# The experts' up matrices in two transfers, with a second wait inside the up product

## What was changed

The up matrices of an expert arrive in two transfers of 1 MB, contraction chunks 0 to 3 and 4 to 7, each with a semaphore of its own. The up product waits for the first before it starts, as before, and for the second ahead of its fifth chunk.

```diff
+        up_rest_in = [sem(f"up_rest_in{q}") for q in range(BUFS)]
...
                 def load_up(e, q):
-                    sp.dma_start(expert_w[:, q * EXPERT:q * EXPERT + UP], experts_in[e, :, 0:UP]).then_inc(up_in[q], 16)
+                    sp.dma_start(expert_w[:, q * EXPERT:q * EXPERT + UP // 2], experts_in[e, :, 0:UP // 2])\
+                        .then_inc(up_in[q], 16)
+                    sp.dma_start(expert_w[:, q * EXPERT + UP // 2:q * EXPERT + UP], experts_in[e, :, UP // 2:UP])\
+                        .then_inc(up_rest_in[q], 16)
...
                         sp.sem_inc(up_in[q], 16)
+                        sp.sem_inc(up_rest_in[q], 16)
                         sp.sem_inc(down_in[q], 16)
...
-            def up_full_block(i, w):
+            def up_full_block(i, w, q, loads):
                 pe.wait_ge(xT_ready, i + 1)
                 pe.wait_ge(hid_ready, i)
                 for k in range(KC):
+                    if k == KC // 2:
+                        pe.wait_ge(up_rest_in[q], loads * 16 + 16)
                     ins = pe.matmul(psD, xT[:, k * P:(k + 1) * P], w[:, 2 * DE * k:2 * DE * k + 2 * DE],
                                     start=(k == 0), stop=(k == KC - 1))
                 ins.then_inc(up_full, 1)
...
-            def up_half_block(i, w):
+            def up_half_block(i, w, q, loads):
...
                 for k in range(KC):
+                    if k == KC // 2:
+                        pe.wait_ge(up_rest_in[q], loads * 16 + 16)
                     for j in range(2):
...
-                            up_full_block(i, w)
+                            up_full_block(i, w, q, loads)
                         with pe.Else():
-                            up_half_block(i, w)
+                            up_half_block(i, w, q, loads)
...
-                    up_full_block(first, expert_buffer(0))
+                    up_full_block(first, expert_buffer(0), 0, L * (E // BUFS))
                 with pe.Else():
-                    up_half_block(first, expert_buffer(0))
+                    up_half_block(first, expert_buffer(0), 0, L * (E // BUFS))
```

## The computation

```python
def _moe(h, w_router, b_router, w1, w3, w2):
    ...                                  # best group of 4, then the top 2 experts in it; gates
    a = jnp.einsum('bld,edf->blef', h, w1)
    g = jnp.einsum('bld,edf->blef', h, w3)
    hid = jax.nn.silu(a) * g * gates[..., None]
    return jnp.einsum('blef,efd->bld', hid, w2)
```

## Baseline

| | before |
|---|---|
| median time of 3 runs | 929.68 us |
| time of the profiled execution | 925.57 us |
| its span | 923.9 us |
| TensorE busy (PE) | 738.1 us, 80% |
| up product, full blocks (L705) | 72.3 us, 160 matmul records, 16 a block |
| up product, half blocks (L714) | 74.4 us, 576 matmul records, 32 a block |
| up transfers (L425) | 22 of 2048 KB, median 14.6 us to landing |
| down transfers (L428) | 22 of 1024 KB, median 11.5 us to landing |
| TensorE in 345 to 440 us | busy 90.15 of 95.00 us, granted clock 1.00, DMA share 0.80 |

### Profiler output for the unedited kernel

How to read it: one execution, slowest core, us unless ns; L and a number is a source line. 1 busy time by engine, 2 the same in 40 slices (tenths; PEclk the granted TensorE clock), 3 DMA queues, 4 the chain that set the end, 5 groups by cost and what they waited for, 6 DMA issues and landing times.

```text
span 923.9 us, 13456 instructions
## 1 busy us (share of the span) xinstructions
PE 738.1 (80%) x4038; PEld 467.3 (51%) x4039; DVE 318.3 (34%) x757; ACT 216.4 (23%) x508; POOL 110.3 (12%) x162
## 2 busy tenths in 40 slices
PE   4899999877983799999149999987799349899810
PEld 1685565545862454545038655555488225445400
DVE  0203203553597300010282221245628761000137
ACT  0421011554011122322124001055500112122310
POOL 0420100000001111113243000000000111011030
PEclk9899999999997799999759999999999669999955
DMA  9992496597066998796492423329421389952141
GB/s 375 407 311 112 155 400 233 208 382 313 8 228 251 383 419 310 270 428 230 150 365 105 177 91 110 130 78 390 194 92 46 121 358 418 424 198 98 47 160 68
DMA packets 38036, 213.45 MB, mean 231 GB/s; under 512 B 7025, under 2 KB 7617, under 8 KB 21073
## 3 DMA queue, kind: packets, MB, share of 16 engines
q1 hardware_dynamic: 19152, 157.39, 43.0%
q0 software_dynamic: 12352, 40.99, 12.2%
q10 hardware_dynamic: 6464, 14.23, 4.3%
HBM read 194.70 MB, written 27.33 MB: 240 GB/s over the span
## 4 chain that ended last, share of the span: by engine, by line
PE 67%; DVE 13%; issue 7%; DMA 6%; ACT 2%; POOL 2%; ACTq 1%; SPq 0%; DVEq 0%; POOLq 0%
PE psum L552 20%; PE psum L705 8%; PE psum L549 7%; PE psum L639 6%; PE psum L714 6%; PE psum L731 4%; PE psum L503 3%; PE psum L742 3%; PE psum L684 3%; PE psum L487 3%; DMA big<-in_weights 2%; DMA v_sb<-h_rows,gcol 1%; POOL shared L1836 1%; PE psum L571 1%; DVE stats L1220 1%
## 5 line engine op out<-in xcount | busy, mean ns | idle before, releaser
L552 PE MATMUL psum<-big 128*128 128x384 f32 x576 | 186.8, 486 | 0.0
L552 PEld LDWEIGHTS psum<-big 128*128 128x128 f32 x576 | 109.1, 190 | 74.8
L1656 DVE SCALAR_TENSOR_TENSOR shared<-shared,psum 128x256 f32<-128x256 f32 x28 | 11.8, 421 | 227.5 <-ACT shared L1141 227.5
L639 PE MATMUL psum<-big 128*128 128x256 f32 x384 | 83.4, 379 | 1.6 <-ACT big L1070 1.6
L639 PEld LDWEIGHTS psum<-big 128*128 128x128 f32 x384 | 72.8, 190 | 11.8 <-issue 2.0
L714 PE MATMUL psum<-big,shared 128*64 128x256 f32 x576 | 74.4, 416 | 3.8 <-ACT shared L1130 2.2
L705 PE MATMUL psum<-big,shared 128*128 128x512 f32 x160 | 72.3, 606 | 0.7 <-issue 0.4
L549 PE MATMUL psum<-big 128*128 128x256 f32 x288 | 66.4, 392 | 1.2 <-ACT big L953 1.2
L549 PEld LDWEIGHTS psum<-big 128*128 128x128 f32 x288 | 56.3, 197 | 10.0 <-ACT big L953 2.0
L714 PEld LDWEIGHTS psum<-big,shared 128*64 128x64 f32 x576 | 45.9, 150 | 27.9 <-issue 9.9
L487 PE MATMUL psum<-const,big 128*128 128x128 f32 x104 | 20.0, 316 | 40.9 <-ACT big L946 28.7
(11 more groups left out here) (262 smaller groups left out, 850.6 us busy)
## 6 DMA issues: line engine op xcount, KB each, us to landing
big<-in_weights SPq DMA_DIRECT2D x80, 1024.0 KB, 7.1
big<-in_experts SPq DMA_DIRECT2D x22, 2048.0 KB, 14.6
big<-in_experts SPq DMA_DIRECT2D x22, 1024.0 KB, 11.5
moe_rows<-ln_b POOLq DMA_DIRECT2D x3, 3584.0 KB, 26.7
moe_rows<-shared ACTq DMA_DIRECT2D x10, 512.0 KB, 3.1
moe_rows<-shared ACTq DMA_DIRECT2D x36, 128.0 KB, 7.0
ln_b<-in_ln POOLq DMA_DIRECT2D x4, 1024.0 KB, 7.8
gate_b<-mod_rows POOLq DMA_DIRECT2D x4, 1024.0 KB, 7.6
```

What stands on the lines that cost most here:

```text
L552: ins = pe.matmul(bank(name)[:, 0:T], w[piece][:, k, part * P:(part + 1) * P], hT[:, k, :], start=(k == 0), stop=(k == KC - 1))
L639: ins = pe.matmul(out, mix[:, k, t * P:(t + 1) * P], w[:, k, :], start=(k == 0), stop=(k == KC - 1), skip_group_check=True)
```

## A guess before measuring

TensorE was taken to set the expert stage's pace. About 0 us removed and 0 to 1.4 us added by second waits, likeliest sum 929.7 + 0.4, gave 930.1 us, with a range of 928.0 to 933.2.

## Timing with the edit

Faster: a run takes 0.53% less time than it did.

The change makes the kernel faster: 924.31 us median of 10 runs (921.66 to 926.32) against 929.55 us before (926.09 to 931.37), a ratio of 0.9947 with a 95% interval of 0.993 to 0.9964. The profiled execution took 922.19 us with a span of 920.5 us, against 925.57 and 923.9 us before.

The account below looks back on a forecast made before the run.

Parts of the forecast that it names:

- TensorE waits for no up matrix: Expert stage, both layers: every up matrix lands before TensorE needs it; slowest at 782.2 us, previous down product until 785.67.
- the second wait costs 0 to 0.05 us in each up product: Middle of each of 28 up products: the wait hides behind queued work, 0 to 1.4 us in all.
- The 0.2 us for each of 28 products: Strongest slower case: the gap ahead of a product is paid again mid-product, 5.6 us in all, giving 935.3 us.
- What is removed from the path is therefore about 0 us: Expert stage: the split gains only where TensorE waits for an up matrix, and no such place was found.
- the same bytes: SyncE's weight transfers: one more to issue per expert, about 0.55 us each on idle SyncE, with bytes unchanged.
- TensorE's pace from 345 to 440 us: Layer one's expert stage: TensorE sets the pace, busy 90.15 of 95 us.
- A gather that lands a little earlier: One of two ways to a faster kernel, 1 or 2 us; chance 0.10 of faster by over 0.2%.
- a smaller issue gap because the code lies elsewhere: Other way to a faster kernel: code placement shrinks an issue gap, 1 or 2 us; chance 0.10 of faster overall.
- The idle time called issue: Idle time in front of L722, 6.2 us in layer two: recurs at the expert loop's turn, begins only after up landings.

## Looking back

### Why the prediction was wrong

It foresaw 930.1 us, no change, in a range of 928.0 to 933.2. The change took 924.31 us, where the kernel before took 929.55.

The main cause: the edit (the up matrices of each expert in two transfers, and a second wait inside the up product) halves the length of the rows in which the up matrices travel, from 16 to 8 KB in a partition, and the gathers of token rows, which share the same 16 DMA engines from another queue, then wait about half as long for each of their turns: the 128 rows of the gather that was late ran over 6.95 us before and 4.38 after. With 8 KB rows in a single transfer, no second wait and no earlier start, the kernel took 924.93 us beside 927.19 before on the same chip, a ratio of 0.9966 (0.9951 to 0.9981); the change itself, beside its own runs of before on another chip, had 0.9964 (0.9946 to 0.9982).

Point by point:

- That TensorE waits for no up matrix was right. The slowest one landed at 782.2 us and was needed from 788.74; nor did the split alone need the second wait to be faster (925.40 against 927.15 us).
- That the second wait costs 0 to 0.05 us in each up product was right within what the runs resolve: put into the kernel alone it gave 927.08 us against 927.19, ratio 1.0005 (0.9994 to 1.0017), so at most 0.06 us each. The 0.2 us for each of 28 products, which was the way to a slower kernel, did not come.
- "What is removed from the path is therefore about 0 us", with "the same bytes". This step failed: 3.2 us came off in layer two's expert stage. It asked only who waits for the thing that was split, and took its measure of TensorE's pace from 345 to 440 us, where the DMA share was 0.80; around the loss it was 1.00 to 1.05. The chain of waits before had a gather from 770.62 to 782.57 us on it, at the time when the engines were full of weights. That transfer shares the engines with the one that was changed, and how long it waits depends on the length of the other's rows, not on their bytes: beside 16 KB rows it landed in 11.9 and 12.1 us in two traces, beside 8 KB in 9.1 to 10.9 in four, beside 4 KB in 8.2.
- A gather that lands a little earlier, or a smaller issue gap because the code lies elsewhere, "could bring 1 or 2 us": all that is faster had 10 chances in 100. The first was the mechanism, named in passing with too small a size, and the issue gap did shrink, but behind the gather and not by the place of the code. The wait for the gather was only 0.33 us before. But behind it came an idle gap of 2.43 us where the same turn of the loop has 1.36 us after the change, and behind that gap TensorE's granted clock fell to the lower of its two levels (1.2 in place of 2.4 GHz) for part of an up product, mean 0.80 in place of 1.00, which took 8.80 us for 7.10. That is 0.4 + 1.1 + 1.7 = 3.2 us. The three came together in both traces with 16 KB rows and in none of the five with shorter rows.
- The idle time called issue was set aside because it "recurs where the loop over four experts turns". It does, but with 2.47, 2.43 and 1.30 us at the three turns of layer two. The first stays at 2.47 to 2.59 us in all seven traces, and in all of them TensorE had idled 1.2 to 2.0 us shortly before it; only the second shrank with the rows.

That the late gather sets the length of this gap is shown by its timing: in the four traces with the longest gaps (1.44 to 2.45 us), two with 16 KB and two with 8 KB rows, the work behind the gap starts 5.53 to 5.61 us after the gather's landing. What fills these 5.5 us is only argued: TensorE's sequencer, held at the transposes until the gather lands, has less of a lead into the branches of the loop's turn. No run took that apart. That the slower clock belongs to the longer gap is read from the traces alone: gaps of 2.43 and 2.45 us went with a product of 8.80 us, gaps of 1.34 to 1.78 us with one of 7.10 or 7.11.

What stays open is the last part of the size. The traces give 2.9 us in layer two (151.7 to 148.8, means over the traces with 16 and 8 KB rows) and nothing that shows in layer one (164.5 and 164.6). On the two other chips the four kernels with shorter rows gained 0.25 to 0.36%, 2.3 to 3.3 us, which agrees. On the first chip the medians differ by 5.2 us, with an interval from 3.3 to 6.5 us (0.36 to 0.7%). The profiles also differ by steps of 2 to 4 us outside the expert stages, some in products that start after an idle time: the first projection of layer two took 10.21 us in the profile of before and 10.18 after, both at a mean granted clock of 0.70, and 8.63 us at 0.83 in a second profile of the changed kernel. Runs of one kernel spread over some 4 to 9 us, of which such steps are likely a part, and no run shows whether the change moves how often they come.

### What to carry to other kernels

Before a transfer is recut, ask who else uses the DMA engines at that time. A small transfer with many short rows, such as a gather of tokens, got its turns between the rows of the big one here, so long rows in the big transfer made the small one late even though the big one was early. Look in the chain of waits for such small transfers, and price a short wait of TensorE together with the gap and the clock behind it. A transfer that lands a microsecond early can still cost, so look at its landing and not only at the wait. And keep a recut on all 128 partitions: cut along the free dimension, not by partitions.

### What was not expected of the hardware

- A weights row of 16, 8 or 4 KB held its DMA engine 611, 309 or 159 ns, and the 128 rows of a 4 KB-row gather beside them ran over 6.9, 4.1 to 4.4 and 3.2 us: about one weights row for each of its 8 rows on an engine.
- A late gather cost 3.2 us though TensorE's wait for it was only 0.33 us: most came through a gap of 2.43 us in place of 1.36 and a granted clock of 0.80 in place of 1.00 over the next up product.
- A gather that landed 0.7 us before TensorE needed it still left a gap of 1.78 us where 1.34 to 1.36 was the least.
- The up matrices in two transfers of 64 partitions each moved at 216 GB/s with all DMA engines full, and the kernel took 1059.97 us, 14% longer.
- 4 KB rows for all expert weights, in 132 transfers in place of 44, cost no time: 922.88 us against 927.19. With all DMA engines full (755 to 800 us) all transfers together moved 409 GB/s, against 424 with 16 KB rows and 419 with 8 KB.
